# Two layers of experts: gathering from the plain rows, with the gate and up weights' rows loaded in the turned order

**Trace summary.** One profiled execution on the slowest core, in us unless ns is written; L12 is line 12 of the kernel. 1 busy time (PEld: TensorE's weight loads), 2 busy tenths in 40 slices (PEclk: granted clock), 3 DMA queues, 4 the chain that ended last, 5 costly groups with the idle time before them and its releaser, 6 DMA issues. The chain is left out here.

```text
span 3748.2 us, 80669 instructions
## 1 busy us (share of the span) xinstructions
PE 3631.9 (97%) x35036; PEld 2094.5 (56%) x35036; DVE 2296.3 (61%) x3959; ACT 1056.5 (28%) x2260; POOL 616.8 (16%) x787
## 2 busy tenths in 40 slices
PE   8999999999999999999999999998999989999997
PEld 5565856677675744545554555554444454555553
DVE  2233333676666645356668777774577878777774
ACT  2343323443443411036531000003353421000003
POOL 3242001110111012100000222210122200222210
PEclk9999999999999999999999999999999999999999
DMA  5101101000001052120059999997211259999996
GB/s 116 29 29 42 30 18 57 19 14 20 13 20 34 16 180 74 22 57 12 18 177 331 389 369 352 359 353 248 85 35 33 108 188 326 395 365 355 359 360 225
DMA packets 335984, 584.17 MB, mean 156 GB/s; under 512 B 117088, under 2 KB 192512, under 8 KB 335632
## 3 DMA queue, kind: packets, MB, share of 16 engines
q1 hardware_dynamic: 319120, 529.72, 40.3%
q0 software_dynamic: 10752, 34.61, 3.7%
q10 hardware_dynamic: 5760, 14.68, 1.1%
HBM read 522.32 MB, written 56.62 MB: 154 GB/s over the span
## 5 line engine op out<-in xcount | busy, mean ns | idle before, releaser
L4503 PE MATMUL bank<-ring,m_hidden_T 128*128 128x512 f32 x1024 | 449.5, 595 | 0.7 <-DVE m_hidden_T L4916 0.7
L4503 PEld LDWEIGHTS bank<-ring,m_hidden_T 128*128 128x128 f32 x1024 | 191.4, 190 | 238.9 <-issue 228.1
L4521 PE MATMUL bank<-ring,m_chosen 128*32 128x256 f32 x3328 | 194.8, 387 | 9.3 <-DVE m_chosen L4899 9.3
L5088 POOL DMA_INDIRECT m_picked<-x_rows,m_pieces x104 | 104.6, 1005 | 536.0 <-DVE m_spare L4923 256.8
L4521 PE MATMUL bank<-X,m_chosen 128*32 128x256 f32 x3328 | 189.1, 379 | 0.0
L4503 PE MATMUL bank<-ring,m_picked_T 128*128 128x512 f32 x384 | 167.9, 593 | 2.4 <-ACT m_picked_T L4672 2.4
L1683 PE MATMUL bank<-hnT,first_block 128*128 128x320 f32 (+3 forms) x512 | 167.7, 478 | 0.7 <-PEq L104 0.7
L4521 PEld LDWEIGHTS bank<-ring,m_chosen 128*32 128x32 f32 x3328 | 106.7, 112 | 99.4 <-issue 23.9
L4521 PEld LDWEIGHTS bank<-X,m_chosen 128*32 128x32 f32 x3328 | 107.5, 110 | 72.1
L4685 ACT ACTIVATE m_hidden<-m_junk 128x512 f32<-128x512 f32 x26 | 16.4, 632 | 455.1 <-DVE m_junk L4946 455.1
L1683 PEld LDWEIGHTS bank<-hnT,first_block 128*128 128x128 f32 x512 | 94.5, 190 | 54.4 <-issue 11.7
(11 more groups left out here) (695 smaller groups left out, 7598.5 us busy)
## 6 DMA issues: line engine op xcount, KB each, us to landing
ring<-in_moe_w_gate_up SPq DMA_DIRECT2D x90, 2048.0 KB, 12.1
ring<-in_moe_w_down SPq DMA_DIRECT2D x256, 512.0 KB, 7.1
ring<-in_moe_w_gate_up SPq DMA_DIRECT2D x96, 512.0 KB, 9.7
m_second_ring<-in_moe_w_gate_up SPq DMA_DIRECT2D x14, 2048.0 KB, 14.5
first_block<-in_w_in SPq DMA_DIRECT2D x23, 512.0 KB, 3.9
w_block<-in_w_in SPq DMA_DIRECT2D x19, 512.0 KB, 3.9
mix<-X SPq DMA_DIRECT2D x16, 512.0 KB, 2.6
x_rows<-X SPq DMA_DIRECT2D x64, 128.0 KB, 4.6
```

What stands on the lines that cost most here:

```text
L4503: m = pe.matmul(banks[j][:, :], lhsT[:, (i % 8) * P:(i % 8 + 1) * P], ring[:, i, j, :], start=i % 8 == 0, stop=i % 8 == KD - 1)
L4521: m = pe.matmul(bank[QUARTER * c4:QUARTER * c4 + QUARTER, 256 * r:256 * r + 256], tokens_(j)[:, QUARTER * r:QUARTER * r + QUARTER], fours[ ...
L5088: gp.indirect_dma_start(xg[:, 256 * q:256 * q + 256], None, x_rows.rearrange("t (a d) -> (t a) d", a=4), bass.IndirectOffsetOnAxis(ap=piec ...
```

**Old kernel.**

- median of three runs: 3749.16 us (3747.47 to 3751.22)
- the profiled execution's own time: 3749.92 us
- its span: 3748.2 us
- TensorE busy: 3631.9 us (97%)
- VectorE busy: 2296.3 us (61%)
- SyncE's DMA queue: 529.72 MB, 40.3% of 16 engines' span
- packets under 512 B: 117088 of 335984

**Reference program.**

```
def expert_choice_moe(x, w_router, w_gate_up, w_down):
    B, S, _ = x.shape
    cap = CAPACITY_FACTOR * S // N_EXPERTS
    aff = jax.nn.softmax((x @ w_router).astype(jnp.float32), axis=-1)
    gates, idx = lax.top_k(jnp.swapaxes(aff, 1, 2), cap)
    bi = jnp.arange(B)[:, None, None]
    xs = x[bi, idx]
    g, u = jnp.split(jnp.einsum('becd,edf->becf', xs, w_gate_up), 2, axis=-1)
    out = jnp.einsum('becf,efd->becd', jax.nn.silu(g) * u, w_down) * gates[..., None].astype(x.dtype)
    return jnp.zeros_like(x).at[bi, idx].add(out)
```

**Change tried.** The permuted copy and every wait for it go. From expert 3 on the pieces are gathered from `rows_saved`, so that after VectorE's transpose the partition `32 a + i` of block `b` holds feature `256 a + 32 b + i`. The rows of the gate and up weights are loaded in that order instead: each 2 MB quarter of experts 3 to 14 by four transfers of 512 KB, one for each slab, and each 512 KB slab of expert 15 by four transfers of 128 KB to 32 partitions each. The semaphore counts follow.

```
         def landed_at(e, i):
             if e in SEVEN and i < 16:
                 return quarter_in[quarter_slot(e, i // 4)].sem, 16 * sum(
-                    x in SEVEN and quarter_slot(x, i // 4) == quarter_slot(e, i // 4) for x in range(e + 1))
+                    (1 if x == SEVEN[0] else 4) for x in SEVEN[:e - SEVEN[0] + 1]
+                    if quarter_slot(x, i // 4) == quarter_slot(e, i // 4))
             at = place(e, i)
-            return landed[at].sem, 16 * sum(place(x, i) == at and not (x in SEVEN and i < 16) for x in range(e + 1))
+            return landed[at].sem, 16 * sum((4 if x == NE - 1 and i < 16 else 1) for x in range(e + 1)
+                                            if place(x, i) == at and not (x in SEVEN and i < 16))
...
+        def turned_rows(e, b, n):
+
+            w = io["moe_w_gate_up_2"][layer][e].rearrange("(a b i) c -> a i b c", a=4, b=KD)
+            return w[:, :, b:b + n, :]
+
...
             def load(e, i):
+                if e == NE - 1 and i < 16:
+                    h, d = i // 8, i % 8
+                    w = turned_rows(e, d, 1).rearrange("a i b (x c) -> a i (b x) c", x=2)
+                    for a in range(4):
+                        sp.dma_start(slot(e, i)[QUARTER * a:QUARTER * a + QUARTER, :, :],
+                                     w[a, :, :, HALF_FF * h:HALF_FF * h + HALF_FF]).then_inc(*landed[place(e, i)].up(16))
+                    return
                 sp.dma_start(slot(e, i), slab(e, i)).then_inc(*landed[place(e, i)].up(16))
...
-                sp.dma_start(to.rearrange("p j x c -> p j (x c)"),
-                             w.rearrange("(j p) c -> p j c", p=P)).then_inc(*quarter_in[quarter_slot(e, q)].up(16))
+                to = to.rearrange("p j x c -> p j (x c)")
+                if e == SEVEN[0]:
+                    sp.dma_start(to, w.rearrange("(j p) c -> p j c", p=P)).then_inc(*quarter_in[quarter_slot(e, q)].up(16))
+                    return
+                w = turned_rows(e, half_rows * down, 4)[:, :, :, FF * right:FF * right + FF]
+                for j in range(4):
+                    sp.dma_start(to[:, j, :], w[:, :, j, :]).then_inc(*quarter_in[quarter_slot(e, q)].up(16))
...
-                if e == 0:
-                    for t in range(NT):
-                        for a in range(4):
-                            sp.dma_start(x_rows[t * P:(t + 1) * P, 256 * a:256 * a + 256].rearrange("p (b i) -> p b i", b=KD),
-                                         X[:, t, :].rearrange("p (b a i) -> p a b i", a=4, b=KD)[:, a, :, :]
-                                         ).then_inc(*pieces_out.up(16))
...
                     ve.wait_ge(*rows_out)
-                    ve.wait_ge(pieces_out.sem, 4 * 16 * NT)
...
-                        gp.indirect_dma_start(xg[:, 256 * q:256 * q + 256], None, x_rows.rearrange("t (a d) -> (t a) d", a=4),
+                        gp.indirect_dma_start(xg[:, 256 * q:256 * q + 256], None, rows_saved.rearrange("t (a d) -> (t a) d", a=4),
...
                         gp.wait_ge(pieced.sem, 1)
-                        gp.wait_ge(pieces_out.sem, 4 * 16 * NT)
```

More of the change, by code:

```diff
@@ L4250, in moe @@
         rows_saved, rows_out = k.rows_saved, (k.rows_out.sem, 16 * NT * (layer + 1))
-        pieces_out = st.sem("pieces_out")
         turned, even, odd, logits, maxed, exped, inverted, affed, aff_turned, aff_taken = (st.sem(n) for n in (
```

**Estimate beforehand.** TensorE was taken to set the pace in the experts' steady part. Removing 9.3 us of idle time and 2 x 2.34 us of lowered clock, 14.0 us, gave 3735 us, range 3729 to 3747, with 0.76 for faster.

**After the run.** Slower: a run takes 41.5% more time than it did.

The changed kernel takes 5305.22 us in the median of four runs (5298.4 to 5309.26), against 3749.51 us before (a fourth run counted in): a ratio of 1.4145, with a 95% interval of 1.4127 to 1.4163. That is 1556 us slower; 14 us faster was forecast.

The account below looks back on a forecast made before the run.

Parts of the forecast that it names:

- The step that failed: Steady part of the experts: TensorE sets the pace, transfers wait for freed buffers, so the new loads change nothing.
- The term that was right: Start of the seven-product experts, each layer: without the stores, idle 9.3 us and lowered clock 2 x 2.34 go, 14.0 us.
- The way to the other side: Last expert: 48 transfers to 32 partitions take over 50 us, some 10 us wait per layer, about 3757 us; slower: 0.10.
- the 25 that were forecast: Last expert's load queue: 48 small transfers at 0.52 us each take about 25 us to issue, slabs still in time.

**Why the prediction was wrong.**

**The main cause.** Each of the new 512 KB transfers read its rows as four groups of 32, with the groups as outermost dimension, and moved 105 GB/s at a DMA share (the mean busy share of the 16 DMA engines) of 0.26, where the old loads had 408 GB/s at 1.03: as four of the 16 engines would. One expert's gate and up weights held the queue of the loads for 81.56 us, and the experts went by at 102 to 103 us each in place of 38.24: 24 experts times 64.0 to 64.9 us is 1537 to 1559 us, against 1556 us measured. With the rows read in eight groups the share was 0.51, the rate 208 GB/s and the time 4404.97 us; with sixteen groups, 1.04, 254 GB/s and 4062.69 us. Only the number of groups was edited; their size and their distance in memory (2 MB, 1 MB and 512 KB) go with it. Distance alone doesn't explain it: for the time that they were busy the engines lost nothing (105 / 0.26 is 404 GB/s, 208 / 0.51 is 408, against 408 / 1.03, or 396, before). What was missing was busy engines.

The Trainium skill states a rule that gives this in "DMA: Bandwidth & Descriptors", section "Why a DMA increments its semaphore by 16 and not by 1": a transfer gets the largest number of engines, up to 16, that divides the size of the slowest dimension of both its sides. The traces agree with it at 4, 8 and 16.

**The step that failed.** "There the new loads move the same bytes in the same 4 KB runs, so I expect nothing from them." Bytes and length of run were the same, but they are not all that a transfer's rate depends on. How its pattern splits over the engines was not asked, though the diff shows it: four groups stand outermost in the new pattern, 128 partitions in the old one. It should have been asked above all because there was little room: the old loads ran at 408 GB/s with the engines busy all the time, and one expert's 12.6 MB need 31 us of TensorE's 38.24 at that rate. So by this estimate a loss of a fifth of the rate, or less with the gathers of tokens beside the loads, makes TensorE wait. In the changed kernel it waits for the new weights, or for VectorE's sums of them, 1343 us in all (614.7 + 491.9 + 236.3), and the transfers set the pace.

**The term that was right.** The prediction took off 14.0 us for the stores of the permuted copy, which delayed the second expert's loads and left TensorE idle before the second of the third expert's seven products. With the copy alone left out and the loads as they were, the kernel took 3733.96 us against 3748.96, 15 us less, and the idle time was gone. It is gone in the changed kernel too; the gain is real and drowned by a loss a hundred times as large.

**The way to the other side.** The prediction's strongest rival was that transfers to 32 partitions use the engines badly, and it priced this at the last expert alone, at some 10 us for each layer. There it counted for little: the 48 small transfers held the queue for 40.44 and 39.87 us in the changed kernel's two layers, and for 32.63 us in the second layer of a run with the other loads in plain order, in place of the 25 that were forecast. In that run TensorE never waited for them, and it took 3742.93 us, some 7 us more than with the old loads for every expert. In the changed kernel each layer's end was longer: TensorE waited 3.8 and 3.6 us for the last expert's slabs, and 16.0 and 15.1 us for VectorE, whose rows are loaded behind them in the queue (in the kernel before 2.7 and 2.3 us for VectorE, and nothing for slabs). How much of that is the small transfers and how much the backlog of the slow loads ahead of them was not separated. The loss was in the loads of the twelve experts ahead of the last one, for which no rival was given.

**All engines alone don't make such loads free.** With the same rows cut by 32 partitions in place of slabs, all engines were busy, but at 217 GB/s, and the kernel took 4232.37 us. The same cut in plain order gave 215 GB/s and 4242.09 us, so 32 partitions at a time are a limit of their own. The Trainium skill has it in "SBUF — State Buffer", section "Door 1: The DMA port swizzle": partitions 0 to 31 reach 8 of 16 ports, for which it gives some 218 GB/s as the limit of large transfers; the 215 and 217 GB/s of the traces agree. With sixteen groups, which used all partitions and engines, the rate was 254 GB/s, and the same transfers in plain order reached 412 GB/s; so there the pattern of the rows costs a further 320 us (4062.69 against 3742.93). Why it does stays open: the groups then lie 512 KB apart, and which partitions an engine writes may differ too, but no run changed either alone. The Trainium skill ("DMA: Bandwidth & Descriptors", section "Latency and other measured facts") reports lower rates for copies between HBM tensors where rows lie large powers of two apart; no run here shows whether that is at work.

**The clock is a consequence.** In the loads' waits the granted clock was 0.59, after TensorE had stood idle for 10 to 26 us at a time, and the same matmuls took up to 1.7 times as long (64 of them 6.18 us in place of 3.64). The chain that ended last runs through transfers and their queue there, with these matmuls at under 1% of it, so by the chain this adds little to the time.

**What to carry to other kernels.**

When a load's pattern is rearranged, look at its outermost dimension before its bytes: with 4 entries it left a quarter of the rate here, with 8 a half. A stage that hides its transfers well says nothing of how much room it has; compare the time that its transfers need at their best rate with the time it has (here 31 of 38.24 us), and take any new pattern as a risk where little is left. A copy on the chip that makes loads regular may be cheap: here it cost 15 us, and the cheapest of the loads in a turned order that were tried cost over 300.

**What the runs showed of the hardware.**

- A DMA share well under 1 while the kernel waited for transfers went with too few engines (0.26 at 105 GB/s, 0.51 at 208); a share of 1 with a low rate went with another limit (1.04 at 215 to 254 GB/s, against 408 to 412 at 1.03).
- Transfers of 512 KB to 32 partitions each moved 215 to 217 GB/s together, in plain and in turned order alike; to 128 partitions in plain order, 412 GB/s.
- All 128 partitions and all engines busy, but rows in sixteen groups 512 KB apart: 254 GB/s in the window shown, 252 to 342 in others.
- Four transfers of 512 KB on one semaphore run as fast as one of 2 MB: 412 against 408 GB/s.
- Transfers behind slow ones took longer too: an expert's eight down slabs, whose loads weren't changed, held the queue for 17 to 21 us in the changed kernel, in place of 12.3 before. It isn't a matter of few engines: behind transfers to 32 partitions, which kept all engines busy, they held it for 17 to 20 us, behind those in sixteen groups for 13 to 17. Why was not tested.
